# Rotary embedding in latent attention: halves exchanged by transfers in SBUF instead of matmuls

**Profile.** The page is one execution under the profiler, slowest core; times in us unless marked ns, Lnnn a source line. Parts: engine busy times, 40 slices in busy tenths (PEclk is TensorE's granted clock), DMA queues, the critical chain, the costliest instruction groups (busy, mean ns, idle before and its releaser), DMA issues. The chain is left out here.

```text
span 3388.5 us, 49511 instructions
## 1 busy us (share of the span) xinstructions
PE 3342.6 (99%) x19558; PEld 2875.4 (85%) x19558; DVE 2429.5 (72%) x3457; ACT 1636.4 (48%) x2407; POOL 82.2 (2%) x108
## 2 busy tenths in 40 slices
PE   8999999999999999999999999999999999999999
PEld 6679988678998899887678899889988768889997
DVE  8669845759872988468885698459854888659863
ACT  5646643456652565336523466336542562335642
POOL 1000001000000000000000000000000000000000
PEclk9999999999999999999999999999999999999999
DMA  4133333213332333233132333233333223233332
GB/s 145 51 99 101 113 100 108 75 50 100 113 106 96 98 113 113 91 102 78 50 100 88 99 113 113 95 105 112 101 105 99 77 63 87 88 99 113 104 103 87
DMA packets 342426, 326.29 MB, mean 96 GB/s; under 512 B 31896, under 2 KB 314228, under 8 KB 342212
## 3 DMA queue, kind: packets, MB, share of 16 engines
q1 hardware_dynamic: 336884, 308.04, 28.5%
q0 software_dynamic: 4432, 13.90, 1.8%
q10 hardware_dynamic: 896, 1.39, 0.2%
HBM read 313.84 MB, written 2.10 MB: 93 GB/s over the span
## 5 line engine op out<-in xcount | busy, mean ns | idle before, releaser
L2294 DVE TENSOR_TENSOR w_lo<-raw,w_hi 128x2048 fp32r<-128x2048 f32 x190 | 435.2, 2291 | 483.6 <-ACT w_hi L1609 482.8
L1609 ACT ACTIVATE w_hi<-raw 128x2048 fp32r<-128x2048 f32 x190 | 364.1, 1916 | 826.8 <-PE products L831 550.7
L975 PE MATMUL products<-seven_x,w_hi 128*128 128x256 f32 x2592 | 463.3, 279 | 0.0
L831 PE MATMUL products<-a_hi,w_hi 128*128 128x512 f32 (+1 forms) x1056 | 425.5, 403 | 4.5 <-DVE X L3392 2.7
L831 PE MATMUL products<-a_hi,w_lo 128*128 128x512 f32 (+1 forms) x1056 | 411.9, 390 | 0.0
L831 PE MATMUL products<-a_lo,w_hi 128*128 128x512 f32 (+1 forms) x1056 | 411.4, 390 | 0.0
L975 PEld LDWEIGHTS products<-seven_x,w_hi 128*128 128x128 f32 x2592 | 395.4, 188 | 0.5
L975 PE MATMUL products<-seven_x,more_hi 128*128 128x256 f32 x1632 | 375.1, 279 | 0.0
L975 PE MATMUL products<-seven_x,w_lo 128*128 128x256 f32 x1296 | 361.6, 279 | 0.0
L975 PEld LDWEIGHTS products<-seven_x,more_hi 128*128 128x128 f32 x1632 | 277.7, 188 | 0.0
L831 PEld LDWEIGHTS products<-a_hi,w_hi 128*128 128x128 f32 (+1 forms) x1056 | 197.9, 187 | 54.6 <-issue 11.5
(11 more groups left out here) (498 smaller groups left out, 7428.2 us busy)
## 6 DMA issues: line engine op xcount, KB each, us to landing
raw<-in_ffn_w SPq DMA_DIRECT2D x244, 512.0 KB, 4.2
raw<-in_w_in SPq DMA_DIRECT2D x108, 512.0 KB, 4.6
raw<-in_w_ffn_in SPq DMA_DIRECT2D x88, 512.0 KB, 4.2
raw<-in_w_ffn_out SPq DMA_DIRECT2D x40, 512.0 KB, 4.5
raw<-in_w_out SPq DMA_DIRECT2D x32, 512.0 KB, 4.0
raw<-in_ffn_w SPq DMA_DIRECT2D x24, 384.0 KB, 3.5
x_sums<-x_sums POOLq DMA_DIRECT2D x12, 512.0 KB, 5.6
raw<-in_w_mem_kv SPq DMA_DIRECT2D x8, 512.0 KB, 4.2
```

Source lines behind the costliest of these rows:

```text
L831: mm = pe.matmul(G[pair][0:m, into + b, 0:n], w[:, s, at:at + m], x, start=(first or into > 0) and k == 0 and q == 0, stop=(last or ends) ...
L975: mm = pe.matmul(out, ww[:, cut], xx[:, part], start=starts and k == 0 and q == 0, stop=name in ("P2", "P3", "P4") and k == 3 and q == 2, ...
L1609: act.activation(w_hi[:, s, :], raw[:, s, :], ACT.Copy).then_inc(hi_ready, 1)
L2294: dve.tensor_tensor(w_lo[:, s, :], raw[:, s, :], w_hi[:, s, :].bitcast(F32), ALU.subtract).then_inc(lo_ready, 1)
```

**Old kernel.**

| | before |
|---|---|
| time, median of 3 runs | 3394.47 us (3394.45 to 3395.31) |
| profiled execution, its own time | 3390.31 us |
| its span in the trace | 3388.5 us |
| TensorE (PE) busy | 3342.6 us, 99% |
| VectorE (DVE) busy | 2429.5 us, 72% |
| ScalarE (ACT) busy | 1636.4 us, 48% |
| GpSimd (POOL) busy | 82.2 us, 2% |
| granted TensorE clock, mean | 0.999 |

**Reference program.**

```python
SEQ, DEPTH, MLA_HEADS, QK_NOPE_DIM, QK_ROPE_DIM = 512, 2, 8, 64, 32

def apply_rope(x, cos, sin):
    half = x.shape[-1] // 2
    x1, x2 = x[..., :half], x[..., half:]
    return jnp.concatenate([x1 * cos - x2 * sin, x2 * cos + x1 * sin], axis=-1)

def mla_branch(cq, ckv, kpe, positions, q_norm, w_uq, kv_norm, w_ukv, w_o):
    q = (rms_norm(cq, q_norm) @ w_uq).reshape(b, s, MLA_HEADS, QK_NOPE_DIM + QK_ROPE_DIM)
    q_nope, q_pe = q[..., :QK_NOPE_DIM], q[..., QK_NOPE_DIM:]
    kv = (rms_norm(ckv, kv_norm) @ w_ukv).reshape(b, s, MLA_HEADS, QK_NOPE_DIM + V_HEAD_DIM)
    k_nope, v = kv[..., :QK_NOPE_DIM], kv[..., QK_NOPE_DIM:]
    q_pe = apply_rope(q_pe, cos[:, :, None, :], sin[:, :, None, :])
    k_pe = apply_rope(kpe, cos, sin)
    # scores = (q_nope k_nope + q_pe k_pe) * scale, causal mask, softmax, @ v, @ w_o
```

**Change tried.** The keys' and the second four heads' halves are exchanged by transfers that GpSimd issues from SBUF to SBUF: two for the keys (to the free partitions 96 to 128 of the same plane), eight for the second heads (plane 1 of `X` to plane 3). The sign of the exchange moves into the sine table, by negative frequencies for the first halves. The second heads are turned as a whole plane of 128 partitions by three operations of VectorE in one place (`turned_second`, ahead of the first scaling), and four more transfers put the heads into `q_head`. The first four heads keep their matmul and their sums head by head.

```diff
-    out[:, 1] = np.tile(f2.astype(np.float32), 2 * P // PE_DIM)
+    out[:, 1] = np.tile(np.concatenate([-f2, f2]).astype(np.float32), P // PE_DIM)
...
-    add("rot_pe", rotate_half(P, PE_DIM // 2))
+    add("rot_pe", np.abs(rotate_half(P, PE_DIM // 2)))
...  TensorE
-                pe.matmul(B5[0:QK, :], rot_pe[0:QK, 0:QK], craw[0:QK, 5, :], start=True, stop=True).then_inc(rot_ready, 1)
...
-                def rotated(u, beside):
-                    pe.wait_ge(pe_copied, c.next("pe_copied"))
-                    pe.matmul((B4[:], G[beside][:, 1, :])[u], rot_pe[:], X[:, u, :], start=True, stop=True).then_inc(rot_ready, 1)
+                def rotated():
+                    pe.wait_ge(pe_copied, c.next("pe_copied", 2) - 1)
+                    pe.matmul(B4[:], rot_pe[:], X[:, 0, :], start=True, stop=True).then_inc(rot_ready, 1)
...
-                    rotated(u, turned_in)
+                    if u == 0:
+                        rotated()
...
                 def first_heads():
-                    pe.wait_ge(rot_used, c.next("rot_used", 2))
+                    pe.wait_ge(rot_used, c.next("rot_used"))
...
                 def later_queries(heads):
-                    pe.wait_ge(rope_ready, c.next("rope_ready", heads))
+                    rest = int(heads > 1)
+                    pe.wait_ge(q_pe_landed[rest], c.next(f"q_pe_landed{rest}", 16 * heads))
...  VectorE, latent_attention
                 maxima(0, row_order)
                 maxima(1, row_order)
-                first_other()
+                turned_second()
                 scale(0)
                 maxima(2, (3,))
                 scale(1)
                 maxima(2, (2, 1, 0))
-                rest_of_other()
...
-                        last_queries()
+                        for rest in range(2):
+                            dve.wait_ge(q_pe_landed[rest], c.next(f"q_pe_landed{rest}", 16 * (1 + 2 * rest)))
...  VectorE, keys
-                dve.wait_ge(rot_ready, c.next("rot_ready"))
-                dve.tensor_tensor(X[turn, 2, :], B5[turn, :], sinT[turn, :], ALU.mult).then_inc(rot_used, c.one("rot_used"))
+                dve.wait_ge(key_swapped, c.next("key_swapped", 32))
+                stepped(dve.tensor_tensor(X[turn, 2, :], craw[QK:P, 5, :], sinT[QK:P, :], ALU.mult))
...  VectorE, second heads
+                def turned_second():
+                    dve.wait_ge(q_pe_swapped, c.next("q_pe_swapped", 16 * 8))
+                    stepped(dve.tensor_tensor(X[:, 3, :], X[:, 3, :], sinT[:], ALU.mult))
+                    stepped(dve.tensor_tensor(X[:, 1, :], X[:, 1, :], cosT[:], ALU.mult))
+                    settled()
+                    dve.tensor_tensor(X[:, 1, :], X[:, 1, :], X[:, 3, :], ALU.add).then_inc(q_pe_turned, 1)
...
-                def first_other():
-                    dve.wait_ge(rope_ready, c.now("rope_ready"))
-                    turned_products(1, G[beside_turned][:, 1, :])
-                def rest_of_other():
-                    turned_plain(1)
-                    turned_queries(1, range(1))
...
-                def last_queries():
-                    turned_queries(1, range(1, 4))
-                    dve.wait_ge(rope_ready, c.now("rope_ready"))
...  GpSimd
+                half = PE_DIM // 2
+                pool.wait_ge(key_biased, c.next("key_biased"))
+                for at in (0, half):
+                    pool.dma_start(craw[QK + at:QK + at + half, 5, :], craw[QK - half - at:QK - at, 5, :]).then_inc(key_swapped, 16)
                 pool.wait_ge(keys_turned, c.next("keys_turned"))
                 pool.dma_start(kv_head[HEAD:QK, :, :], ...).then_inc(keys_landed, 16)
+                pool.wait_ge(pe_copied, c.next("pe_copied", 2))
+                for at in range(0, P, half):
+                    other = at ^ half
+                    pool.dma_start(X[at:at + half, 3, :], X[other:other + half, 1, :]).then_inc(q_pe_swapped, 16)
+                pool.wait_ge(q_pe_turned, c.next("q_pe_turned"))
+                for j in range(4):
+                    pool.dma_start(q_head[HEAD:QK, 4 + j, :], X[j * PE_DIM:(j + 1) * PE_DIM, 1, :]).then_inc(q_pe_landed[min(j, 1)], 16)
```

More of the change, by code:

```diff
@@ L532, in two_blocks @@
         even_read, pe_copied = sem("even_read"), sem("pe_copied")
+        key_biased, key_swapped, q_pe_swapped = sem("key_biased"), sem("key_swapped"), sem("q_pe_swapped")
+        q_pe_turned, q_pe_landed = sem("q_pe_turned"), [sem(f"q_pe_landed{j}") for j in range(2)]
         four_ready, four_copied = sem("four_ready"), sem("four_copied")
@@ L1519, in _ @@
                         pe.wait_ge(even_read, c.next("even_read"))
-                    turned_in = c.group % 2
                     heads_piece([[(head_columns(k, QK, slice(0, 4), slice(HEAD, QK)), both(k)) for k in range(3)]],
@@ L1537, in other_heads @@
                     all_read_out()
-                    pe.wait_ge(rot_used, c.next("rot_used"))
                 def later_queries(heads):
-                    pe.wait_ge(rope_ready, c.next("rope_ready", heads))
+                    rest = int(heads > 1)
+                    pe.wait_ge(q_pe_landed[rest], c.next(f"q_pe_landed{rest}", 16 * heads))
                 last_pair = latent_attention(first_heads, other_heads, later_queries)
@@ L2159, in _ @@
                         act.activation(craw[0:QK, 5, :], X[0:QK, 2, :], ACT.Identity,
-                                       bias=col("b_kpe", l, 0, QK)).then_inc(bias_done, 1)
+                                       bias=col("b_kpe", l, 0, QK)).then_inc(key_biased, 1)
+                        act.wait_ge(key_biased, c.next("key_biased"))
+                        act.sem_inc(bias_done, 1)
                     if j == 0:
@@ L2740, in ffn, with latent_attention @@
                 low_and_square((DC - 2, DC - 1), next_gain)
-            def latent_attention(leave, beside, gap, first_other, rest_of_other, last_queries):
+            def latent_attention(leave, beside, gap, turned_second):
                 def maxima(i, rows):
@@ L3280, in _ @@
                 turn = slice(HEAD, QK)
-                dve.wait_ge(rot_ready, c.next("rot_ready"))
-                dve.tensor_tensor(X[turn, 2, :], B5[turn, :], sinT[turn, :], ALU.mult).then_inc(rot_used, c.one("rot_used"))
+                dve.wait_ge(key_swapped, c.next("key_swapped", 32))
+                stepped(dve.tensor_tensor(X[turn, 2, :], craw[QK:P, 5, :], sinT[QK:P, :], ALU.mult))
                 stepped(dve.tensor_tensor(craw[turn, 5, :], craw[turn, 5, :], cosT[turn, :], ALU.mult))
                 settled()
-                dve.wait_ge(rot_used, c.now("rot_used"))
                 dve.tensor_tensor(craw[turn, 5, :], craw[turn, 5, :], X[turn, 2, :], ALU.add).then_inc(
@@ L3289, in _, with turned_first @@
                 dve.wait_ge(keys_turned, c.now("keys_turned"))
-                def turned_products(u, product):
+                def turned_first():
                     dve.wait_ge(rot_ready, c.next("rot_ready"))
-                    dve.tensor_tensor(X[:, 2 - 2 * u, :], product, sinT[:], ALU.mult).then_inc(rot_used, c.one("rot_used"))
-                def turned_plain(u):
-                    stepped(dve.tensor_tensor(X[:, u, :], X[:, u, :], cosT[:], ALU.mult))
+                    dve.tensor_tensor(X[:, 2, :], B4[:], sinT[:], ALU.mult).then_inc(rot_used, c.one("rot_used"))
+                    stepped(dve.tensor_tensor(X[:, 0, :], X[:, 0, :], cosT[:], ALU.mult))
                     settled()
                     dve.wait_ge(rot_used, c.now("rot_used"))
-                def turned_queries(u, heads):
-                    for j in heads:
+                    for j in range(4):
                         rows_j = slice(j * PE_DIM, (j + 1) * PE_DIM)
-                        dve.tensor_tensor(q_head[turn, 4 * u + j, :], X[rows_j, u, :], X[rows_j, 2 - 2 * u, :],
+                        dve.tensor_tensor(q_head[turn, j, :], X[rows_j, 0, :], X[rows_j, 2, :],
                                           ALU.add).then_inc(rope_ready, c.one("rope_ready"))
+                def turned_second():
[4 more added lines that the diff above has]
+                    dve.tensor_tensor(X[:, 1, :], X[:, 1, :], X[:, 3, :], ALU.add).then_inc(q_pe_turned, 1)
                 def queries_out(u):
@@ L3319, in _ @@
                 queries_out(0)
-                turned_products(0, B4[:])
-                turned_plain(0)
-                turned_queries(0, range(4))
+                turned_first()
                 split_lo()
-                beside_turned = queries_out(1)
-                def first_other():
-                    dve.wait_ge(rope_ready, c.now("rope_ready"))
-                    turned_products(1, G[beside_turned][:, 1, :])
-                def rest_of_other():
-                    turned_plain(1)
-                    turned_queries(1, range(1))
+                queries_out(1)
+                dve.wait_ge(rope_ready, c.now("rope_ready"))
                 def leave(i):
@@ L3351, in gap @@
```

(5 more changed lines are left out.)

**Outcome.** The edit hardly moved the run time (+0.16%).

| | before | after |
|---|---|---|
| time, median of 20 runs each | 3394.46 us (3392.47 to 3398.39) | 3400.45 us (3395.81 to 3402.62) |
| ratio | | 1.0016, 95% interval 1.0010 to 1.0022 |
| profiled execution, its own time | 3390.31 us | 3399.43 us |
| its span | 3388.5 us | 3397.6 us |
| PE busy | 3342.6 us, 99% | 3345.5 us, 98% |

The account below looks back on a forecast made before the run. VectorE was taken to bound the kernel around the change, TensorE later; +1.4 us of delay less 0.4 us for earlier matmuls and recovered gaps gave 1.0 us per layer, 2 us for two layers: 3396.5 us, range 3390.5 to 3402.

Parts of the forecast that it names:

- The delay of the first scaling: Three whole-tile VectorE operations, 2.1 us together, ahead of the first scaling make it come 1.4 us later.
- the step from the first scaling's delay to the end of the stage: Behind the first scaling, most of the 1.4 us reaches the end through ScalarE's third exponentials; 1.0 us per layer remains.
- The removed matmuls: On TensorE, removing two matmuls of 1.02 us each per layer brings only about 0.2 us per layer.
- The transfers: Ahead of VectorE's need: eight issues take about 5 us, landing 2 to 4 us, so they stay off the path.
- a clear slowdown if they landed 3 us late: Eight late transfers stop VectorE ahead of the first scaling, giving 3403 us; slower by over 0.2% had chance 0.14.
- That VectorE, not TensorE, sets the pace around the change: Around the change TensorE waits for VectorE's key copy, row maxima and first scaled probabilities, so VectorE bounds there.
- the saving of 2 us a layer: VectorE's later operations on the second heads go, saving about 2 us per layer, expected to become waits.

**Why the prediction had the direction and missed the size.**

The kernel was predicted to take 3396.5 us, 2 us more, and took 3400.45 us, 6.0 us more by the medians, a ratio of 1.0016 (1.0010 to 1.0022). That lies inside the range that was given, 3390.5 to 3402 us, but nothing in the sum stood for the clock, so that the range took it in was luck. The main cause of the slowdown is that VectorE turns the second heads with three whole-tile operations ahead of the softmax's first scaling, where one stood: TensorE's wait for the first scaled probabilities grew from 0.70 to 2.03 us, and in layer two of the profiled execution TensorE's granted clock fell to half for about 6.8 us behind it. Two runs show it from both sides. With the unchanged kernel's cosine product and first sum moved ahead of the first scaling, and nothing else changed, the time rose by a ratio of 1.0014 (1.0005 to 1.0023). With the changed kernel's cosine product and sum moved back behind the second scaling, and all transfers kept, it was level with the unchanged kernel, 1.0002 (0.9993 to 1.0011).

- **The delay of the first scaling** was predicted as 1.4 us, of which about 1.0 us a layer would reach the end after the gains. Measured from the layer's first key copy, the scaling came 1.43 us later in layer two (25.44 us against 24.01). In layer one, where the clock stayed full, the stage from the first key copy to the last output copy grew from 69.42 to 70.59 us, by 1.17 us. Up to here the step held.
- **The missing term** was the clock. The sum priced the wait only as lost time. In layer two the same waits were followed by half clock, and the stage grew by 3.20 us, 2.0 us more than in layer one. The step that failed is the step from the first scaling's delay to the end of the stage: the products behind the wait were taken at their old durations, and four transposes took 1.12 us there instead of the 0.66 us of the unchanged kernel. In the trace of the unchanged kernel there was no half clock in this stretch that could have given a row for it. By the rows of this one execution, 1.17 us in each layer and 2.0 us for each fall, an estimate is 4.4 us with one fall and 6.4 us with two; the interval of the measured ratio stands for 3.4 to 7.5 us. With the two removed matmuls put back, unused, the same wait came with a fall in layer two alone as well, and its stage took 1.9 us more than that of layer one (72.48 us against 70.56).
- **How often the clock fell** can be judged only roughly, from the mean granted clock of each execution, which is on record to 0.001. A stretch of 6.8 us at half clock lowers it by 0.001 (half of 6.8 us over 3398 us). But the mean also holds half clock elsewhere: each trace ends with some behind its last matmul (0.50 over the last 3.5 us of the unchanged kernel's), and two have some in their first 30 us. With the three operations ahead of the first scaling (the changed kernel, the same with the two matmuls put back, and the unchanged kernel with its work moved ahead) 33 of 42 executions had a mean of 0.998 or less; in the unchanged kernel and the changed one with the cosine product and sum moved back, or with the second heads left unturned, none of 55 had. In the changed kernel the one execution at 0.999 took 3395.8 us, the twelve at 0.998 a median of 3399.6 us and the seven at 0.997 one of 3401.2 us.

The Trainium skill, "TensorE: Matmul & The Clock Gate", section "HAM oscillation — how this bites in real kernels", describes a matmul kernel whose TensorE waits for data between groups of matmuls and finds its clock halved when they resume. This case agrees in part: 0.50 was granted from 2760 to 2766 us, with the waits of 0.93 and 2.03 us ahead of it, but in layer one waits of 0.90 and 2.03 us left the clock at 1.00.

- **The removed matmuls** were predicted to bring about 0.2 us a layer, and no more, since TensorE would wait for VectorE in their place. The waits came: that for the key copy grew from 0.25 to 1.10 us, and a new wait of 0.93 us stood among the scores. The gain of 0.2 us did not: with the two matmuls put back, unused, the stage of layer one took 70.56 us against 70.59 us without them, and the ratio was 1.0015 (1.0006 to 1.0025).
- **The transfers** were predicted to stay off the path, and to become a clear slowdown if they landed 3 us late. The eight for the second heads were issued in 3.86 us (about 5 predicted), landed 1.8 us after issue (2 to 4 predicted), and VectorE did not wait. With the second heads' three operations on VectorE left out and all transfers kept the ratio was 1.0003 (0.9994 to 1.0012).

The Trainium skill, "DMA: Bandwidth & Descriptors", section "Anatomy of one DMA — SWDGE (gpsimd) path", gives about 2.0 us plus the bytes' time for a transfer that GpSimd issues. The 1.8 us of these 32 KB transfers within SBUF is close to that and a little under it; the keys' two transfers of the same size took 2.3 us.

- **That VectorE, not TensorE, sets the pace around the change** was the prediction's starting point, and it holds only for places. VectorE's key copy and row maxima made TensorE wait in the changed kernel (1.10 and 0.93 us), and three operations ahead of the first scaling made it wait 2.03 us. But the second heads' work as the unchanged kernel places it was not on the path, although VectorE was busy there almost without a gap (21.43 of the 22 us from 2742 us on): with all of that work left out of the changed kernel, the stage took 69.32 and 69.30 us against 69.42 us. The first scaling came no earlier, as VectorE waited 0.40 us for ScalarE's exponentials of the first head, and later 1.28 us for those of the third. So the saving of 2 us a layer became waits, as predicted.

What stays open is why the same waits let the clock fall in layer two and not in layer one of the same execution, and what sets the length of a fall, about 6.8 us here and about 3.4 us in each layer of the unchanged kernel with its work moved ahead. The single trace of the unchanged kernel shows no fall in this stage.

**What to carry to other kernels.**

In a pipeline of several engines an operation's place can decide what it costs: with two of the three operations behind the second scaling the kernel was level with the one before (ratio 1.0002, 0.9993 to 1.0011), and with all three ahead of the first scaling it was slower (1.0016, 1.0010 to 1.0022). An engine that is busy almost without a gap is not thereby the bound; take its work out and see whether the stage gets shorter. And where a change makes TensorE wait about 2 us among small products, allow for half clock on what follows as a second price, which may come or not: here it came in four of six such stages, and in the two executions that had it in one layer only, that layer took 2.0 and 1.9 us more than the other.

**What the runs showed of the hardware.**

In a kernel whose TensorE is busy 98% of the time, half clock beside a single wait of about 2 us was not expected. Each trace has two layers with this stage. With the wait for the first scaling at 2.03 us (the changed kernel, and the one with the unused matmuls) the clock fell in layer two and not in layer one; with the wait at 2.13 us (the unchanged kernel with the work moved ahead, where the 24 score matmuls ahead of the wait ran without a recorded gap) it fell in both. With waits of 0.6 to 0.7 us at the same place it fell in none of the six stages of the three other traces. In the kernel with the unused matmuls the fall began before the wait was over: 0.78 was granted from 2757 to 2758 us, and TensorE resumed at 2757.92 us.
